# Half of the input projection moved beside the prompt's attention

## The diff under test

The projection's own stage keeps the first 1304 columns, in four chunks of 326. The other 1552 are projected in four parts of 388 columns, one beside each head pair of the prompt's attention: 40 matmuls a part, two behind each of the first 16 units and one behind each of the next eight, into the PSUM banks 6 and 7; ACT moves each finished bank to `pj`. Their weights come in two buffers, the first two parts loaded in the projection's stage, the other two in the attention's. The loads of the first 1304 columns are issued in the norm's block instead of in a block before it. `hT` lives until the attention ends; to make room, page buffers are allocated per round (the second pair after the attention), and the attention's and the bias stage's scratch lies in other buffers.

```diff
+FIRST = COL["qg"]
+PCH = 4
+PCW = FIRST // PCH
+FILL = (D_IN - FIRST) // HPG
...
-def norm_transposed(nc, S, tag, x, xn, gain, out_T):
+def norm_transposed(nc, S, tag, x, xn, gain, out_T, loads=None):
...
                     sp.dma_start(gcol[:], gain.rearrange("(k p) -> p k", p=P)).then_inc(s_g, 16)
+                if loads is not None:
+                    loads(sp)
...
+def load_fill(S, sp, j, par):
+    rows = S.w_in.rearrange("(k p) n -> p k n", p=P)
+    at = FIRST + j * FILL
+    sp.dma_start(S.wf[:, par], rows[:, :, at:at + FILL]).then_inc(S.s_wf[par], 16)
...
+        def loads(sp):
+            rows = S.w_in.rearrange("(k p) n -> p k n", p=P)
+            sp.dma_start(w[:, :, 0:PCW], rows[:, :, 0:PCW]).then_inc(s_w0, 16)
+            for c in range(1, PCH):
+                sp.dma_start(w[:, :, c * PCW:(c + 1) * PCW], rows[:, :, c * PCW:(c + 1) * PCW]).then_inc(s_w, 16)
+
+        norm_transposed(nc, S, "norm1", S.x, S.x, S.norm1_g, hT, loads)
...
+                for j in range(2):
+                    load_fill(S, sp, j, j)
...
+    FILLS = [range(2 * k, 2 * k + 2) if k < 16 else range(k + 16, k + 17) if k < 24 else () for k in range(NU + 2)]
...
-        lent = S.kv[:, 1].rearrange("p b n d -> p (b n d)")
-        q = lent[:, 0:SEQ]
-        s, p, pT = (lent[:, SEQ + i * 1024:SEQ + (i + 1) * 1024].rearrange("p (a n) -> p a n", a=2) for i in range(3))
+        q = S.ogla[:, 0, :]
+        s, p = S.ogla[:, 1:3, :], S.ogla[:, 3:5, :]
+        pT = part(S, "q", 0, 2)
...
+                for j in range(2):
+                    sp.wait_ge(s_fm, (j + 1) * NT)
+                    load_fill(S, sp, j + 2, j)
...
+                def fill(jj, par, i):
+
+                    t, k = divmod(i, KD)
+                    if i == 0:
+                        pe.wait_ge(S.s_wf[par], jj * 16 + 16)
+                    if k == 0:
+                        pe.wait_ge(s_ff, (jj * 2 + par) * NT + t + 1)
+                    mm = pe.matmul(S.ps[:, 6 + (par * NT + t) % 2, 0:FILL], S.hT[:, k, t * P:(t + 1) * P],
+                                   S.wf[:, par, k, :], start=(k == 0), stop=(k == KD - 1))
+                    if k == KD - 1:
+                        mm.then_inc(s_fm, 1)
...
                             if k >= 2:
                                 values(j, k - 2)
+                            for i in FILLS[k]:
+                                fill(jj, par, i)
...
+                def fill_moved(jj, par, t):
+                    act.wait_ge(s_fm, (jj * 2 + par) * NT + t + 1)
+                    act.activation(S.pj[:, t, bass.ds(jj * 2 * FILL + (FIRST + par * FILL), FILL)],
+                                   S.ps[:, 6 + (par * NT + t) % 2, 0:FILL], ACT.Copy).then_inc(s_ff, 1)
...
+                        if k in (5, 9, 13, 17):
+                            fill_moved(jj, par, (k - 5) // 4)
...
+                    fill_moved(jj, par, NT - 1)
```

More of the change, by code:

```diff
@@ L47 @@
     COL[_n] = sum(SIZES[m] for m in list(SIZES)[:list(SIZES).index(_n)])
-PCH = 6
-PCW = D_IN // PCH
+FIRST = COL["qg"]
+PCH = 4
+PCW = FIRST // PCH
+FILL = (D_IN - FIRST) // HPG
 DMAX = PAST + DEC_T - 1
@@ L145, in _ @@
                     last.then_inc(s_tr, 1)
+def load_fill(S, sp, j, par):
+    rows = S.w_in.rearrange("(k p) n -> p k n", p=P)
+    at = FIRST + j * FILL
+    sp.dma_start(S.wf[:, par], rows[:, :, at:at + FILL]).then_inc(S.s_wf[par], 16)
 def project_in(nc, S):
     with ExitStack() as ctx:
-        w = sb(nc, ctx, "w_in_sb", [P, KD, D_IN])
-        hT = sb(nc, ctx, "hT", [P, KD, TOK])
+        w = sb(nc, ctx, "w_in_sb", [P, KD, FIRST])
+        hT = S.hT
         s_w0 = nc.alloc_semaphore("w_in_first_columns_loaded")
         s_w = nc.alloc_semaphore("w_in_other_columns_loaded")
+        def loads(sp):
[4 more added lines that the diff above has]
+        norm_transposed(nc, S, "norm1", S.x, S.x, S.norm1_g, hT, loads)
+        s_mm = nc.alloc_semaphore("proj_bank_ready")
+        s_free = nc.alloc_semaphore("proj_bank_free")
         with nc.Block() as block:
@@ L296, in attention_setup @@
         vec = sb(nc, ctx, "bias_vec", [H, LVEC])
-        flipped = sb(nc, ctx, "toep_flipped", [P, H, 512])
+        flipped = S.mix[:].rearrange("p t d -> p (t d)")[:, 0:H * 512].rearrange("p (h n) -> p h n", h=H)
         sflip = sb(nc, ctx, "sbias_flipped", [P, PAST + DEC_T])
@@ L323, in _ @@
                 sp.wait_ge(s_rv, 16)
-                sp.dma_start(flipped[:], bass.AP(S.rv_t, DMAX - 384 - (P - 1), [[1, P], [LVEC, H], [1, 512]])).then_inc(s_t, 16)
+                sp.dma_start(flipped, bass.AP(S.rv_t, DMAX - 384 - (P - 1), [[1, P], [LVEC, H], [1, 512]])).then_inc(s_t, 16)
                 for bb in range(2):
@@ L477, in prompt_attention @@
         s_fin = nc.alloc_semaphore("pa_unit_added")
+        s_fm = nc.alloc_semaphore("pa_projection_summed")
+        s_ff = nc.alloc_semaphore("pa_projection_moved")
         def width(u):
@@ L526, in values @@
                     mm.then_inc(s_pv, 1)
[L528 to L536, removed]
+                with pe.Fori(0, HPG // 2) as jj:
+                    for par in range(2):
+                        j = jj * 2 + par
+                        pe.wait_ge(s_q, j + 1)
+                        for k in range(NU + 2):
+                            if k < NU:
+                                scores(j, k)
+                            if 1 <= k <= NU:
+                                turn(j, k - 1)
+                            if k >= 2:
+                                values(j, k - 2)
+                            for i in FILLS[k]:
+                                fill(jj, par, i)
             @block.vector
@@ L585, in _ @@
             def _(act):
-                with act.Fori(0, HPG) as j:
+                def fill_moved(jj, par, t):
+                    act.wait_ge(s_fm, (jj * 2 + par) * NT + t + 1)
+                    act.activation(S.pj[:, t, bass.ds(jj * 2 * FILL + (FIRST + par * FILL), FILL)],
+                                   S.ps[:, 6 + (par * NT + t) % 2, 0:FILL], ACT.Copy).then_inc(s_ff, 1)
+                act.sem_inc(s_ff, 2)
+                with act.Fori(0, HPG // 2) as jj:
+                  for par in range(2):
+                    j = jj * 2 + par
                     for k in range(NU + 1):
+                        if k in (5, 9, 13, 17):
+                            fill_moved(jj, par, (k - 5) // 4)
                         if k < NU:
@@ L613, in load_pages, with round_buffers @@
     S.pt = sb(nc, ctx, "sa_pages", [1, DEC_B * NPAGE], I32)
-    S.kv = sb(nc, ctx, "sa_kv", [P, 2, 2, NPAGE, 512])
-    S.wn = sb(nc, ctx, "sa_win", [P, 2, 2, 4, 256])
-    S.vn = sb(nc, ctx, "sa_vnew", [DEC_T, 2, 2, 2, P])
+    S.kv, S.wn, S.vn = [], [], []
+    round_buffers(nc, S, ctx)
     S.s_pages = nc.alloc_semaphore("sa_pages_loaded")
     S.s_round = [nc.alloc_semaphore("sa_even_loaded"), nc.alloc_semaphore("sa_odd_loaded")]
+def round_buffers(nc, S, ctx):
+    i = len(S.kv)
+    S.kv.append(sb(nc, ctx, f"sa_kv{i}", [P, 2, NPAGE, 512]))
+    S.wn.append(sb(nc, ctx, f"sa_win{i}", [P, 2, 4, 256]))
+    S.vn.append(sb(nc, ctx, f"sa_vnew{i}", [DEC_T, 2, 2, P]))
 def load_round(S, sp, r):
@@ L627, in load_round @@
             page = sp.value_load(S.pt[0:1, b * NPAGE + n:b * NPAGE + n + 1], min_val=0, max_val=S.cache_kv.shape[0] - 1)
-            sp.dma_start(S.kv[:, par, bb, n, :],
+            sp.dma_start(S.kv[par][:, bb, n, :],
                          S.cache_kv[bass.ds(page, 1)].rearrange("a p s g d -> p (a s g d)")).then_inc(S.s_round[par], 16)
-        sp.dma_start(S.wn[:, par, bb, :, :],
+        sp.dma_start(S.wn[par][:, bb, :, :],
                      S.cache_win[b].rearrange("(n p) s g d -> p n (s g d)", p=P)).then_inc(S.s_round[par], 16)
-        sp.dma_start(S.vn[:, par, bb, 0, :], S.kv_sample[b, :, 3].rearrange("t g d -> t (g d)")).then_inc(S.s_round[par], 16)
-        sp.dma_start(S.vn[:, par, bb, 1, :],
+        sp.dma_start(S.vn[par][:, bb, 0, :], S.kv_sample[b, :, 3].rearrange("t g d -> t (g d)")).then_inc(S.s_round[par], 16)
+        sp.dma_start(S.vn[par][:, bb, 1, :],
                      S.win_sample[b, WIN - DEC_T:WIN, 1].rearrange("t g d -> t (g d)")).then_inc(S.s_round[par], 16)
@@ L707, in _ @@
                                         mm = pe.matmul(cps[g * DK:(g + 1) * DK, bb, k, :, n * NSUB:(n + 1) * NSUB],
-                                                       kv[:, par, bb, n, k * P + g * DK:k * P + (g + 1) * DK],
+                                                       kv[par][:, bb, n, k * P + g * DK:k * P + (g + 1) * DK],
                                                        S.w16[:, k * 2 + g], start=True, stop=True)
@@ L716, in _ @@
                             for i in range(4):
-                                src = (kv[:, par, bb, part3 * 4 + i, 2 * P:3 * P] if part3 < 2 else wn[:, par, bb, i, 0:P])
+                                src = (kv[par][:, bb, part3 * 4 + i, 2 * P:3 * P] if part3 < 2 else wn[par][:, bb, i, 0:P])
```

(14 more changed lines are left out.)

## The program it belongs to

```python
h = rmsnorm(x, norm1_g)                       # (tokens, 1024)
q_n, kc, vc, ks, vs, kw, vw, gate, \
    q_g, k_g, v_g, a_low, r_g = split_cols(h @ w_in)   # 2856 columns
# sparse attention (NSA) uses the first 1304 columns (q_n ... gate):
o_cmp, o_slc = nsa_global(q_n, kc, vc, ks, vs, ...)    # compressed and selected keys
o_win = window_attn(q_n, kw, vw, ...)                  # last 512 keys
o_nsa = rmsnorm(g0 * o_cmp + g1 * o_slc + g2 * o_win)  # g: sigmoid of the gates
# gated linear attention (GLA) uses the last 1552 columns (q_g ... r_g):
o_gla = rmsnorm(gla_scan(q_g, k_g, v_g, log_a, state)) * silu(r_g)
x1 = x + concat(o_nsa, o_gla) @ w_out
y = x1 + peer(rmsnorm(x1), ...)               # 16384 experts, most of the time
```

## Baseline

| what | value |
|---|---|
| median of three runs | 3158.04 us (3157.11 to 3159.59) |
| the profiled execution's own time | 3158.47 us |
| its span in the trace | 3156.4 us, mean granted clock 0.85 |
| PE busy / DVE / ACT | 2745.2 / 1524.2 / 746.1 us |
| projection, PE matmuls (L173) | 193.5 us, 480 instructions |
| prompt's attention, PE scores / transposes / values | L499, L509, L520 and L524 |

### One profiled run, no edit

The page is one execution under the profiler, slowest core; times in us unless marked ns, Lnnn a source line. Parts: engine busy times, 40 slices in busy tenths (PEclk is TensorE's granted clock), DMA queues, the critical chain, the costliest instruction groups (busy, mean ns, idle before and its releaser), DMA issues. The chain is left out here.

```text
span 3156.4 us, 38524 instructions
## 1 busy us (share of the span) xinstructions
PE 2745.2 (87%) x12666; PEld 2088.8 (66%) x12666; DVE 1524.2 (48%) x3516; ACT 746.1 (24%) x1315; POOL 154.2 (5%) x147
## 2 busy tenths in 40 slices
PE   3993899877737668989969999899999999999999
PEld 2441566545426534666658999788888788888887
DVE  0013555321155323777887777333332655555554
ACT  1000333211111013222123444222222322222222
POOL 0000000000011000000000000111110100000000
PEclk9996555555555579988989999999999999999999
DMA  5003200222000030212113444666665776677664
GB/s 181 0 0 115 67 0 0 67 68 67 2 20 1 16 127 29 74 65 70 50 64 137 186 186 186 207 206 207 208 206 190 256 245 244 233 243 246 242 233 162
DMA packets 190693, 402.94 MB, mean 128 GB/s; under 512 B 18765, under 2 KB 110877, under 8 KB 181350
## 3 DMA queue, kind: packets, MB, share of 16 engines
q1 hardware_dynamic: 171894, 334.82, 31.2%
q0 software_dynamic: 18736, 67.38, 6.2%
HBM read 329.26 MB, written 76.72 MB: 129 GB/s over the span
## 5 line engine op out<-in xcount | busy, mean ns | idle before, releaser
L1395 PE MATMUL ps<-pu_h_parts,pu_uT_parts 128*128 128x512 f32 x3072 | 744.0, 398 | 0.0
L1981 PE MATMUL ps<-pd_v_parts,pd_w_parts 128*128 128x512 f32 x3072 | 699.0, 390 | 7.1 <-DVE pd_w_parts L2046 7.1
L1981 PEld LDWEIGHTS ps<-pd_v_parts,pd_w_parts 128*128 128x128 f32 x3072 | 578.5, 188 | 127.6 <-DVE pd_w_parts L2046 7.5
L1395 PEld LDWEIGHTS ps<-pu_h_parts,pu_uT_parts 128*128 128x128 f32 x3072 | 577.1, 191 | 116.4
L1418 DVE TENSOR_TENSOR pu_uT_parts<-ps,pu_uT_parts 128x512 fp32r<-128x512 f32 x256 | 165.0, 686 | 430.2 <-ACT pu_uT_parts L1403 427.6
L2042 DVE TENSOR_TENSOR pd_v_parts<-pd_v,pd_v_parts 128x1024 fp32r<-128x1024 f32 x128 | 157.0, 1226 | 295.5 <-ACT pd_v_parts L2008 295.5
L2008 ACT ACTIVATE pd_v_parts<-pd_v 128x1024 fp32r<-128x1024 f32 x128 | 135.6, 1060 | 478.0 <-PE ps L1981 467.2
L1410 ACT ACTIVATE pu_act<-ps 128x512 f32<-128x512 f32 x128 | 76.5, 598 | 571.6 <-PE ps L1395 571.6
L173 PE MATMUL ps<-w_in_sb,hT 128*128 (+1 forms) x480 | 193.5, 566 | 2.4 <-DVEq L185 2.4
L1386 PE MATMUL ps<-ident,pu_u 128*128 128x128 f32 x1024 | 140.2, 281 | 57.4 <-DVE pu_uT_parts L1418 29.5
L1386 PEld LDWEIGHTS ps<-ident,pu_u 128*128 128x128 f32 x1024 | 120.7, 144 | 74.0 <-issue 46.8
(11 more groups left out here) (374 smaller groups left out, 2988.4 us busy)
## 6 DMA issues: line engine op xcount, KB each, us to landing
pu_u<-in_peer_u SPq DMA_DIRECT2D x128, 512.0 KB, 3.6
pd_v<-in_peer_v SPq DMA_DIRECT2D x64, 1024.0 KB, 7.5
acts<-pu_act SPq DMA_DIRECT2D x128, 256.0 KB, 2.0
gm<-gm_block SPq DMA_DIRECT2D x8, 4096.0 KB, 12.1
pd_act<-acts SPq DMA_DIRECT2D x64, 512.0 KB, 3.6
pd_gates<-gm SPq DMA_DIRECT2D x64, 512.0 KB, 4.8
sa_kv<-in_cache_kv SPq DMA_DIRECT2D x64, 256.0 KB
w_in_sb<-in_w_in SPq DMA_DIRECT2D x6, 1904.0 KB, 17.6
```

What stands on the lines that cost most here:

```text
L1395: mm = pe.matmul(S.ps[:, 2 + r % 2, :], S.uT[:, r % 2, a, k, :], S.hs[:, b, k, :], start=(k == 0 and a == b), stop=(k == KD - 1 and a == 1))
L1981: mm = pe.matmul(S.ps[:, i, :], ws[:, r, a, t * P:(t + 1) * P], vs[:, r, b, c * 512:(c + 1) * 512], start=(first and a == b), stop=(last a ...
```

## Forecast, written ahead of the run

TensorE was taken as the bound twice: projection streaming at clock 1.00, prompt's attention busy at 0.50. Sum: 3158 - 105 (projection) - 18 (start) - 5 (attention) = 3030, plus 10 for clock fallback: 3040 us, range 3005 to 3120.

## On the chip

Change in run time: -3.5%.

| | before | after |
|---|---|---|
| median | 3157.62 us (3157.11 to 3159.59, four runs) | 3049.01 us (3042.51 to 3051.38, four runs) |
| ratio | | 0.9653, interval 0.9636 to 0.967 |
| span in the trace, granted clock | 3156.4 us, 0.85 | 3045.0 us, 0.884 |

The kernel became 109 us faster; the two traces differ by 111.4 us. First two rows of the slices of the profile after.

The account below looks back on a forecast made before the run.

Parts of the forecast that it names:

- moving work between stages was worth nothing by itself: Projection and prompt's attention: moved matmuls find only about 12 of 258 us idle, so moving alone gains nothing; the clock decides.
- 105 us leave the projection: Projection's stage: moving 1552 of 2856 columns out removes 105 us from it.
- The start gains 18 us: Kernel start: 5.3 MB instead of 11.7 load under the norm's 21 us instead of before it, saving 18 us.
- The attention's own 245 us of PE work halve, and some 25 us of waits come to it (148 us): Prompt's attention: at clock 1.00 its own PE work becomes about 123 us, plus some 25 of waits on DVE and ACT.
- The stage keeps its length (253 us): Prompt's attention: own work, 105 us of moved matmuls and waits make about 253 us, so the moved work comes free.
- 10 us for stretches in which the clock falls back: Longest attention tiles: only one moved matmul goes with each unit, the clock may fall back; 10 us added.
- The added dense full-row matmuls raise the clock: Prompt's attention: added dense 128-row matmuls, about 45% of the stage's work, raise TensorE's clock from 0.50 to 1.00.
- The page buffers' split and the later loads move nothing: Page buffers and later weight loads: claimed to move nothing on the path.
- The rival, a clock that stays at 0.50, would give 3233 us: Prompt's attention: clock stays 0.50, stage takes about 456 us, kernel 3233 us; chance of slower 0.17.

## Looking back

### Why the prediction was right

The forecast was 3040 us (3005 to 3120), faster; measured were 3049.01.

**Main cause.** The moved matmuls raised TensorE's granted clock in the prompt's attention from 0.50 (1.2 GHz) to 0.97, nearly all of it at 2.4 GHz, so that the attention's own PE work took little more than half as long and the moved work filled the time set free: 257.3 us of stage became 268.8 with 320 more instructions in it, while the projection's stage fell from 194.6 to 88.9. That it is the clock, and that the moved work causes it, is shown by the kernel before with useless matmuls of the same shape in the same places: its attention took 269.0 us at clock 0.97, and the kernel only 5 us more. The same move with 64 of the 128 rows in use left the clock at 0.50, and the kernel took 3201.35 us, 44 more than before. So moving work between stages was worth nothing by itself, as the prediction said. The other gain, 18.1 us, is the earlier start of the norm.

- *105 us leave the projection.* Measured 105.7.
- *The start gains 18 us.* Measured 18.1. The reason was only partly right: it spoke of a load that ran alone before the norm and would now run under it. But it had run under the norm before too (251 to 256 GB/s from 34 to 55 us); what held the norm back was the issuing of the loads, not their arrival. With fewer columns to issue and that issuing put back ahead of the norm, the projection started at 43.9 us instead of 55.4, and issuing them inside the norm brought the last 6.6 (37.3).
- *The attention's own 245 us of PE work halve, and some 25 us of waits come to it (148 us).* Held in the sum, not in its parts. The selected-keys unit with 512 keys took 3.96 us before, from its score matmul to the next (444.10 to 448.06), and 2.03 us after, from its score matmul to its first moved one (261.83 to 263.86):

```profile
444.10 2.07 PE L499 MATMUL ps<-ksT,sa_kv 64*128 64x512 f32 x2
448.06 2.07 PE L499 MATMUL ps<-kwT,sa_kv 64*128 64x512 f32 x2
...
261.83 1.12 PE L532 MATMUL ps<-ksT,mix 64*128 64x512 f32 x2
263.86 0.87 PE L522 MATMUL ps<-w_in_later_columns,hT 128*128 128x388 f32 x2
```

  Added up over the stage, each group of matmuls taken from its start to the next one's start, the own work took 133 us instead of 123, and PE's waits for other engines 11 instead of 25: 144.5 us together.
- *The stage keeps its length (253 us).* This term was mis-sized; the stage measured 268.8. The moved work was put at 105 us, but takes 119 at full clock, and took 124 with its part of the stretches at half clock. By the rate of the projection (193.53 us for 480 instructions of 476 columns) two instructions of 388 columns need 0.66 us, but the next scores began 0.80 us after their start (255.30 to 256.10); four need 1.31 and took 1.46. Over 64 places with four and 32 with two that is 14 us. The weight load of the scores starts only with them:

```profile
255.24 0.30 PEld L522 LDWEIGHTS ps<-w_in_later_columns,hT 128*128 128x128 f32 x2
256.10 0.29 PEld L532 LDWEIGHTS ps<-kwT,mix 64*128 64x128 f32 x2 [0.55 <-issue]
```

  The Trainium skill ("TensorEngine Tiling (Array Packing)", Key Properties) says that changing the tiling mode, not just the tile, drains TensorE; the trace agrees in that the step from 128-row matmuls to the 64-row scores costs about 0.14 us, while the step to transposes on 128 rows costs 0.05 us (0.71 us for two moved instructions, 335.22 to 335.93). That the drain is the cause was not tested.
- *10 us for stretches in which the clock falls back.* Held in size, not in place. The clock was at about 0.50 for 5.3 us at the entry, for 3.5 us at 341 and for 6.8 us at 406, 15.6 us in all, which cost about half of that, 8 us. The last two lie at the steps to the third and the fourth head pair, where the last two of a head pair's 26 steps carry no moved matmul and PE waits 2.4 us for the queries; the step to the second head pair is built the same and kept 1.00, and why is open. Through most of the longest tiles, where the prediction looked for the loss, the clock stayed at 1.00. The windows of the stage after the change (length; busy PE, PEld, DVE, ACT, POOL; granted clock, DMA share, GB/s):

```profile
206.15:211.40 5.25, 5.25 (x11) 2.81 (x12) 1.16 (x4) 1.42 (x4) 0.00 (x0) 0.51 0.38 113
211.40:341.00 129.60, 123.79 (x540) 70.91 (x539) 63.79 (x244) 43.43 (x153) 0.00 (x0) 1.00 0.19 59
341.00:344.50 3.50, 3.50 (x8) 1.62 (x7) 0.65 (x3) 2.30 (x6) 0.00 (x0) 0.51 0.30 112
344.50:405.90 61.40, 59.56 (x262) 34.04 (x260) 30.73 (x118) 20.81 (x72) 0.00 (x0) 1.00 0.00 0
405.90:412.70 6.80, 5.77 (x11) 3.12 (x12) 1.58 (x5) 1.15 (x5) 0.00 (x0) 0.50 0.00 0
412.70:474.00 61.30, 59.62 (x262) 34.04 (x260) 30.58 (x118) 20.81 (x73) 0.00 (x0) 1.00 0.00 0
```

- *The added dense full-row matmuls raise the clock.* Held, but on thin grounds. The prediction argued from one stretch of the trace of before (clock 0.88 from 670 to 674 us) and from the 64-row scores. The attention's own transposes and most of its values use 128 rows too, and its clock was 0.50; full rows alone did not do it, as the last section shows.
- *The page buffers' split and the later loads move nothing.* Nothing contradicts it: with both in place and only the loads of the first columns put back ahead of the norm, the sample tokens' attention took 211.3 us, against 214.6 before.
- *The rival, a clock that stays at 0.50, would give 3233 us.* It did not occur; the nearest case, the moved work on half of the rows, took 3201 with a stage of 423 us instead of 456, partly because half-row matmuls overlap with scores on the other rows.

The forecast was 9 us too low. Between the two traces 111.4 us were gained where 118 were forecast, and the attention's stage makes up that difference: it grew by 11.5 us, and the sum had allowed it 5. In it the moved work took 19 us more than its 105, and the own work and the waits 3.5 less than their 148; of these 15.5 us more, 10 had been set aside for the slow stretches. That the errors of the parts cancel this far is luck. From the sample tokens' attention on the kernel took 1.9 us more in the trace, far within the spread that the last section tells of.

### What to carry to other kernels

A stage in which PE is 95% busy can still be at half clock: read the granted clock beside the busy share, and ask how many of the rows the matmuls use and how densely columns stream. Dense full-row work moved into such a stage can come nearly free, here 320 instructions for 11.5 us, but it has to be spread and there has to be enough. With useless matmuls in the kernel before, a fifth of the change's number, spread, lengthened the stage by 43 us, and the full number, put behind the first unit of each head pair, by 111. Test the clock before the move with matmuls that compute nothing; one short edit tells whether the real one will pay. Here it gave a stage of 269.0 us, and the real move 268.8.

### What the runs showed of the hardware that was not expected

- PE's busy share does not hold the clock: with useless full-row matmuls bunched behind the first unit of each head pair, the clock was 1.00 in the bunch, 0.95 in the 3.7 us behind it, and then 0.50 for 58 us with PE busy in 55.6 of them. The Trainium skill ("TensorE: Matmul & The Clock Gate", What's actually happening) says that the gate goes by how busy PE has been recently; this holds here only if busy is not taken as the profile's busy share, since 98% busy (415.1 of 423.3 us) with half the rows in use in the moved matmuls also stayed at 0.50.
- Full rows and a busy share of 100% are not enough either. In the sample tokens' attention of the kernel before, PE ran 128-row matmuls of 16 columns, with 64 columns of weights, without a pause from 656.4 to 666.7, and from 658 to 666 the clock was 0.50. It rose only behind the 128-row transposes of 128 columns that followed; this is the rise from which the prediction argued:

```profile
656.44 10.33 PE L707 MATMUL ps<-w,sa_kv 128*64 128x16 f32 x128 [1.23 <-DVE toep L890]
...
660.00:662.00 2.00, 2.00 (x28) 2.00 (x27) 0.00 (x0) 0.00 (x0) 0.00 (x0) 0.50 0.73 252
```

- The same instructions take different times as the clock varies. The sample tokens' attention has the same PE instructions in all kernels (after the change some of its buffers lie elsewhere). It took 204.7 us at clock 0.63 in the kernel with the spread useless matmuls, 206.1 at 0.62 with all six loads issued inside the norm and nothing moved, 211.1 at 0.60 with the bunches, 211.3 at 0.60 with the work moved and the loads ahead of the norm, 214.6 at 0.59 before and 221.5 at 0.55 after the change. PE's waits for other engines were nearly the same in the three of them that were compared (before, after, and with only the loads changed): 19.2 us for one copy by ACT, 11.1 us for the compressed keys. That is 17 us of spread in a stage whose instructions nobody touched, as much as the smaller part of this change was worth. The kernel before as a whole took between 3142 and 3162 us from run to run. What picks the level, be it the time at which the stage starts or else, stays open.
